# The chunk steps of a hybrid decoder layer: numerators before the product of keys and values, state copy and addition behind the second dense third

**Trace summary.** The page is one execution under the profiler, slowest core; times in us unless marked ns, Lnnn a source line. Parts: engine busy times, 40 slices in busy tenths (PEclk is TensorE's granted clock), DMA queues, the critical chain, the costliest instruction groups (busy, mean ns, idle before and its releaser), DMA issues.

```text
span 956.0 us, 16149 instructions; the slowest of 8 cores (944.5 to 956.0 us)
## 1 busy us (share of the span) xinstructions
PE 846.3 (89%) x5081; PEld 439.4 (46%) x5081; DVE 583.3 (61%) x1007; ACT 313.3 (33%) x687; POOL 225.1 (24%) x267
## 2 busy tenths in 40 slices
PE   0698999876776879999899999999999999899995
PEld 0343545543433434545454544545454465454442
DVE  3553234678778657766565756666575554656764
ACT  2432235532332255632221111212111123446453
POOL 1000027744444112110120020202000000455564
PEclk9898999999999899999999999999999999999998
DMA  8750144316135491122143051513209042011212
GB/s 191 184 154 10 34 89 97 118 45 158 50 119 107 147 180 42 45 67 45 50 90 83 23 111 45 133 45 79 76 23 175 3 89 46 0 67 46 91 67 89
DMA packets 18867, 79.15 MB, mean 83 GB/s; under 512 B 2770, under 2 KB 3538, under 8 KB 14562
## 3 DMA queue, kind: packets, MB, share of 16 engines
q0 software_dynamic: 4464, 29.91, 17.5%
q1 hardware_dynamic: 14322, 48.21, 15.5%
HBM read 94.97 MB, written 13.08 MB: 113 GB/s over the span
## 4 chain that ended last, share of the span: by engine, by line
PE 69%; DVE 13%; issue 6%; DMA 6%; ACT 3%; POOL 1%; DVEq 1%; ACTq 0%; POOLq 0%; SPq 0%
PE psum L334 66%; DVE arena L929 2%; DMA arena<-w_in 2%; DMA arena<-sC 2%; DMA arena<-xT 1%; PE psum L531 1%; DVE arena L1023 1%; ACT arena L824 1%; DVE arena L1137 1%; DMA arena<-gscr 1%; DVE arena L1024 1%; DVE arena L1025 1%; DVE arena L1074 1%; POOL arena L1445 1%; DVE arena L1042 1%
## 5 line engine op out<-in xcount | busy, mean ns | idle before, releaser
L334 PE MATMUL psum<-arena 128*128 128x512 bf16 (+4 forms) x4428 | 813.0, 343 | 50.6 <-DVE arena L929 19.1
L334 PEld LDWEIGHTS psum<-arena 128*128 128x128 bf16 (+1 forms) x4428 | 397.4, 100 | 432.3 <-issue 80.1
L1125 DVE TENSOR_TENSOR arena<-arena,psum 128x512 f32<-128x512 f32 x240 | 160.2, 684 | 36.0 <-PE psum L334 35.5
L849 ACT ACTIVATE arena<-psum 128x512 f32<-128x512 f32 (+2 forms) x160 | 81.9, 515 | 297.1 <-PE psum L334 278.6
L1162 DVE TENSOR_TENSOR arena<-arena,psum 128x512 bf16<-128x512 f32 (+2 forms) x160 | 92.3, 583 | 132.4 <-ACT arena L849 130.3
L1375 POOL DMA_DIRECT2D arena<-w_down x8 | 4.4, 546 | 283.9 <-DVE arena L1117 152.9
L824 ACT ACTIVATE arena<-arena 128x1024 bf16<-128x1024 f32 x45 | 47.3, 1051 | 53.2 <-POOL arena L1445 39.9
L1445 POOL TENSOR_TENSOR arena<-arena 128x512 f32<-128x512 f32 (+1 forms) x38 | 47.9, 1280 | 12.3 <-DVE arena L1234 11.7
L1137 DVE SCALAR_TENSOR_TENSOR arena<-arena 128x1024 bf16<-128x1024 f32 x30 | 43.3, 1442 | 8.7 <-POOL arena L1394 5.9
L929 DVE SCALAR_TENSOR_TENSOR arena<-arena 128x512 bf16<-128x512 f32 (+3 forms) x64 | 31.9, 568 | 24.1 <-ACT arena L659 24.1
L835 ACT ACTIVATE arena<-psum 128x1024 bf16<-128x1024 bf16 x30 | 30.4, 1016 | 38.5 <-PE psum L531 38.5
(11 more groups left out here) (190 smaller groups left out, 579.3 us busy)
## 6 DMA issues: line engine op xcount, KB each, us to landing
arena<-w_up POOLq DMA_DIRECT2D x8, 1024.0 KB, 10.1
arena<-w_down POOLq DMA_DIRECT2D x8, 1024.0 KB, 9.1
arena<-sC SPq DMA_DIRECT2D x16, 512.0 KB, 4.2
yT<-arena SPq DMA_DIRECT2D x15, 512.0 KB, 2.6
arena<-xT SPq DMA_DIRECT2D x6, 1024.0 KB, 7.1
arena<-xR SPq DMA_DIRECT2D x3, 2048.0 KB, 9.7
arena<-gscr SPq DMA_DIRECT2D x16, 256.0 KB, 3.8
sCo<-arena SPq DMA_DIRECT2D x8, 512.0 KB, 2.7
```

The source lines that it names most:

```text
L334: inst = pe.matmul(out, l, r, start=(i == 0), stop=(i == len(pairs) - 1))
L849: act.activation(out=rtmp[i % 2][:, 0:n], in_=Pf(banks.of('up', fb, fc, tb))[:, 0:n], func=AF.Relu).then_inc(*ACT.up('relu', i))
L1125: dve.tensor_tensor(out=xr(t)[:, hs], in0=xr(t)[:, hs], in1=Pf(banks.of(*key, t, half)), op=ALU.add).then_inc(*DVE.up('out', *key, t, half))
```

**Timings so far.**

- time, median of 3 runs: 956.11 us (955.75 to 958.08)
- the profiled execution: its time, its span: 957.66 us, 956.0 us
- spans of the 8 cores: 944.5 to 956.0 us
- busy share of the span, PE, DVE, ACT, POOL: 89%, 61%, 33%, 24%
- granted PE clock, mean of the slowest core: 0.970

**Computes.**

```python
def step(carry, xs):
    C, n, m = carry
    ...
    scores = jnp.einsum('bthd,bshd->btsh', qc, kc) * dmat
    num = (jnp.einsum('btsh,bshv->bthv', scores, vc)
           + decay[..., None] * jnp.einsum('bthk,bhkv->bthv', qc, C))
    den = jnp.sum(scores, axis=2) + decay * jnp.einsum('bthk,bhk->bth', qc, n)
    h = num / jnp.maximum(jnp.abs(den), jnp.exp(-m_t))[..., None]
    ...
    C_new = cdec[..., None, None] * C + jnp.einsum('bsh,bshk,bshv->bhkv', w, kc, vc)
    n_new = cdec[..., None] * n + jnp.einsum('bsh,bshk->bhk', w, kc)
    return (C_new, n_new, m_new), h
```

**Modification.** In each step `num` moves ahead of the second dense third on TensorE and `kv` behind it. On ScalarE the copy of `num` and the squares move ahead of the second third, the state copy behind it. On VectorE the state addition moves behind the second third, and the scaling of the previous chunk (`scaled`) ahead of it. On GpSimd the decay of the state (`ctmp`) moves behind the gates of the second third and the decay matrix of chunk i+2. Waits that stood for the last use of a step now name `kv` in place of `num`.

```diff
 (pe_program, step i)
                 dense(i, 0)
-                bank('pair', DVE, 'kv', i)
...
-                inst.then_inc(*PE.up('kv', i))
-                dense(i, 1)
                 bank('pair', ACT, 'num', i)
                 pe.wait_ge(*DVE.at('out', 'S', i))
...
                 inst.then_inc(*PE.up('num', i))
+                dense(i, 1)
+                bank('pair', DVE, 'kv', i)
...
+                inst.then_inc(*PE.up('kv', i))
                 dense(i, 2)
 (act_program, step i)
                 dense(i, 0)
-                if i + 1 < NT:
-                    act.wait_ge(*DVE.at('Cst', i))
-                    if i > 0:
-                        act.wait_ge(*PE.at('num', i - 1))
-                    act.activation(out=Cb[(i + 1) % 2][:, :, 0:129], in_=Cst[:, :, 0:129], func=AF.Copy).then_inc(*ACT.up('Cb', i + 1))
-                dense(i, 1)
                 act.wait_ge(*PE.at('num', i))
...
+                dense(i, 1)
+                if i + 1 < NT:
+                    act.wait_ge(*DVE.at('Cst', i))
+                    act.activation(out=Cb[(i + 1) % 2][:, :, 0:129], in_=Cst[:, :, 0:129], func=AF.Copy).then_inc(*ACT.up('Cb', i + 1))
                 dense(i, 2)
 (dve_program, weigh; then step i)
-                    dve.wait_ge(*PE.at('num', i - 2))
+                    dve.wait_ge(*PE.at('kv', i - 2))
...
                 dense(DENSE[3 * i])
+                if i > 0:
+                    scaled(i - 1)
+                dense(DENSE[3 * i + 1])
                 dve.wait_ge(*PE.at('kv', i))
...
                 DVE.table['dve', ('Cst', i)] = DVE.n
-                if i > 0:
-                    scaled(i - 1)
-                dense(DENSE[3 * i + 1])
                 if i > 1:
                     gated(i - 2)
 (pool_program, step i)
                 gates(i, 0)
+                gates(i, 1)
+                if i + 2 < NT:
+                    decay(i + 2)
                 if i + 1 < NT:
                     pool.wait_ge(*DVE.at('Cst', i))
...
-                gates(i, 1)
-                if i + 2 < NT:
-                    decay(i + 2)
                 gates(i, 2)
 (sp_program: loads that reuse a block's memory)
-                    sp.wait_ge(*PE.at('num', LAST_CHUNK[tb]))
+                    sp.wait_ge(*PE.at('kv', LAST_CHUNK[tb]))
...
-            sp.wait_ge(*PE.at('num', 14))
+            sp.wait_ge(*PE.at('kv', 14))
...
-            sp.wait_ge(*PE.at('num', 15))
+            sp.wait_ge(*PE.at('kv', 15))
```

More of the change, by code:

```diff
@@ L488, in pe_program @@
                 inst.then_inc(*PE.up('num', i))
+                dense(i, 1)
+                bank('pair', DVE, 'kv', i)
+                pe.wait_ge(*DVE.at('out', 'kT', i))
+                pe.wait_ge(*ACT.at('out', 'v', i))
+                pe.wait_ge(*POOL.at('v_one', tb))
+                for h in range(4):
+                    inst = pe.matmul(pair()[:, h // 2, h % 2, :], kw[i % 2][:, h, :], vb(i)[:, h, 0:129], start=True, stop=True)
+                inst.then_inc(*PE.up('kv', i))
                 dense(i, 2)
```

**Outcome.** The kernel needs nearly the same time, 0.32% less.

| | before | after |
|---|---|---|
| time, median | 957.38 us (6 runs) | 954.0 us (6 runs) |
| ratio, 95% interval | | 0.9968 (0.9955 to 0.998) |
| span of the profiled execution, slowest core | 956.0 us (core 1) | 952.2 us (core 6) |
| busy us of VectorE over the span | 583.3 | 593.5 |

The kernel became 3.4 us faster, 0.3%.

The account below looks back on a forecast made before the run. From about 195 us neither TensorE (some 18 of 25 us busy) nor VectorE (some 19) is full; they wait in turns. Removing 18 us of waits, less 5 returning, leaves 13: 956 less 13 is 943 us, range 930 to 957.

Parts of the forecast that it names:

- VectorE's load of 19.3 in 25 us stays: In the convolution part of the chunk stage, VectorE's busy time was to stay at 19.3 of 25 us.
- TensorE's numerators no longer wait for the state addition, 24.5 us: In the chunk stage, numerators waited 24.5 us in ten waits for the state addition; about three quarters would be removed.
- VectorE's waits for late dense products (13.2 us) and for the squares (11.7 us) go with it: VectorE's chunk-stage waits, 13.2 and 11.7 us, counted as the same time seen from the other side, not added.
- Three quarters of the 24.5 us won (18 us), less 5 us that come back as waits for the PSUM banks of the dense projections: 13 us: Sum for the chunk stage: 18 us of numerators' waits removed, 5 us of idle returning as dense-bank waits, 13 us left.
- The gain carries on to the end: At the stage's end, out projection and decode-state load start earlier, so the whole 13 us reaches the kernel's end.
- The strongest way to slower, stalls behind ScalarE's copies: Numerator and state copies hold up TensorE and VectorE 2 us in most of sixteen steps: 962 us; slower had chance 0.13.

**Why the prediction was wrong.**

The forecast was 943 us, 13 us faster; the kernel took 954.0, 3.4 us faster. The main cause is that the change gave back most of its gain through collisions between VectorE and GpSimd over data in SBUF, which the forecast didn't look for. With GpSimd's three large instructions of a step replaced by ones that keep it busy as long and move hardly any data, the same change is worth 13.4 us (945.9 to 932.6); with these instructions merely cut to a sixteenth of their columns it is worth 9.5 (941.7 to 932.2).

- *VectorE's load of 19.3 in 25 us stays.* This is the step that failed. From 195 to 320 us VectorE was busy 98.29 us before and 107.21 after, mostly with the same work. What its instructions took beyond the shortest of their kind in any trace of this case grew from 22.8 to 34.0 us over the chunk stage. The scaling of the previous chunk went from 862 to 1192 ns, a copy of two columns from 449 to 723, while an instruction that reads PSUM stayed at 686 ns.
- *TensorE's numerators no longer wait for the state addition, 24.5 us.* Right. No such wait is left after the change.
- *VectorE's waits for late dense products (13.2 us) and for the squares (11.7 us) go with it.* Right; hardly any of either is left.
- *Three quarters of the 24.5 us won (18 us), less 5 us that come back as waits for the PSUM banks of the dense projections: 13 us.* The total holds for the change of order as such (9.5 to 13.4 us where little collides), but partly by luck, since both terms were off and made up for each other. Not three quarters but all of the numerators' waits went, and not 5 us came back: TensorE's waits for dense banks and for the bank of the transposes rose from 10.6 to 31.3 us. Where GpSimd is kept busy on little data they rose from 2.8 to 18.4, by 15.6 us, against 28.6 us of numerators' waits that went, which leaves 13.0. So most of that return is from the new order and not from the collisions.
- *The gain carries on to the end.* Right: the stage ended 4.4 us earlier, the kernel 3.4.
- *The strongest way to slower, stalls behind ScalarE's copies.* None of TensorE's three longest waits in the stage ends with ScalarE.

Why it collides more: GpSimd's scaling of q starts when its power of the step before is done, and that power follows VectorE's own last small instructions of the step. So the two run in step. While the power runs (1.01 us), VectorE reads scores from PSUM (0.69 us, as ever); when GpSimd's large instructions start, VectorE comes to instructions that read SBUF alone. The change moved the decay matrix right behind the scaling of q, and the scaling of the previous chunk to where both of them run. With GpSimd's order alone put back the kernel took 950.7 us, 3.1 us less than the whole change; with VectorE's gating alone moved ahead, which parted the two-column copy from GpSimd, 948.5 us. The Trainium skill states the rule in SBUF — State Buffer, "Who interferes with whom": VectorE and GpSimd share a pair of ports, an instruction of VectorE with two inputs in SBUF or in a two-port mode competes with a GpSimd instruction that reads SBUF, and whichever starts second blocks until the other is done. The traces here agree for the large instructions: the copy of two columns, 0.16 us alone, took 0.97 and ended with GpSimd's instruction.

The split isn't settled to the last microsecond. The kernels with GpSimd's instructions cut leave most of the decay out. The granted clock of TensorE also differed: 0.95 from 195 to 320 us before, 0.88 after, 0.97 from 195 to 295 us in the changed kernel with GpSimd kept busy on little data. It made 72 matmuls of the stage take 20.1 us in place of 12.7. What that cost the kernel was not measured apart; as VectorE waited only some 3 us for TensorE from 195 to 320 us after the change, by estimate it can have cost little more than that there.

**What to carry to other kernels.**

When a reordering makes one engine the limit, look beyond the waits it removes to what else runs beside that engine's instructions at their new place. On VectorE, compare the mean of each shape with its shortest instance, best with one from a trace in which the partner is cut, since where all instances collide the shortest is slow too. The difference names the instructions that collide, and the GpSimd rows of the same microseconds name the partner. Put VectorE's instructions that read PSUM beside GpSimd's large ones, and don't pack GpSimd's large instructions against each other where VectorE works in SBUF.

**What the runs showed of the hardware.**

- A VectorE instruction that reads SBUF alone and starts behind a large instruction of GpSimd was held for most of what was left of it, whatever its own size: a copy of two columns went from 0.16 to 0.97 us, a first tap of 0.48 us to 1.28. Where VectorE started first (the scaling of a chunk, 0.23 us ahead), it kept its 0.68 us, and GpSimd's instruction took 1.36 us where it takes 1.05 otherwise. Instructions of VectorE of 512 columns with one operand in PSUM took 0.67 to 0.69 us with or without GpSimd beside them.
- How long GpSimd runs isn't what counts. A power of 4 elements per partition takes it 1.03 us and held up none of 47 VectorE instructions beside it (0.006 us on average). Here the measurement differs from that section of the Trainium skill (SBUF — State Buffer, "Who interferes with whom"), by which the pair is held for the whole instruction.
- The kernel before also paid: with the three large GpSimd instructions cut it took 941.7 us for 957.7, and 945.9 with GpSimd kept busy as long.
